# Partner-row modulation on ScalarE, attention end products on GpSimd, weight casts between the first groups, masks ahead of a batch's scores

### What is the reference?

```python
def modulate(x, shift, scale):
    return x * (1.0 + scale[:, None, :]) + shift[:, None, :]

# one layer; x (4, 8192, 1024) float32, 4 heads of 2 x 64 (q, k) and 128 (v), D_FF 2816
mod = c_act @ w_ada[l] + b_ada[l]
sh1, sc1, g1, sh2, sc2, g2 = jnp.split(mod, 6, axis=-1)
h = modulate(x, sh1, sc1)
proj = h @ w_in[l]                                   # q, k, v | z, 2560 columns
a = diff_attention(q, k, v_a, lam)                   # causal: (softmax(q1 k1^T) - lam softmax(q2 k2^T)) v
a = rms_norm(a, subln_g[l]) * (1.0 - lam_init)       # over the 128 values of a head
u, vs = jnp.split(jax.nn.gelu(z), 2, axis=-1)
g_out = spatial_gating(u, vs, ...)                   # u * (W_s layer_norm(vs) + b) in chunks of 128 rows
mixed = jnp.concatenate([a, g_out], axis=-1) @ w_out[l]
x = layer_norm(DEEPNORM_ALPHA * x + (1.0 + g1)[:, None, :] * mixed, ln1_g[l], ln1_b[l])
h = modulate(x, sh2, sc2)
f = (jax.nn.silu(h @ w_gate[l]) * (h @ w_up[l])) @ w_down[l]
x = layer_norm(DEEPNORM_ALPHA * x + (1.0 + g2)[:, None, :] * f, ln2_g[l], ln2_b[l])
```

### What does the change do?

It has five parts. (1) The x steps of partner rows (t=1) are done by ScalarE as an activation with scale and bias; those of own rows stay on VectorE, and each side has its own semaphore. (2) ScalarE casts four of the ten half tiles of w_in at its start; casts 4 to 7 stand behind the k groups of own rows of slot 0, casts 8 and 9 behind two v groups. (3) The two products, the subtraction and the square at a run's end go from VectorE to GpSimd (epb); reduce, normalisation and copies stay on VectorE. (4) The mask products of both pairs of a batch come ahead of all its scores. (5) At the end the load of the last slot's mixed rows for heads 0 to 2 and its w_out groups come earlier, and the last head's transposed rows are copied straight into mixT. A second buffer for b_ada rows is added.

```diff
     for h in range(4):
-        out += two("k", j, 0, h) + zn1[h:h + 1]
+        out += two("k", j, 0, h) + zn1[h:h + 1] + ([("wc", 4 + h)] if j == 0 else [])
     out += [("kst", j, 0)]
     for tb in range(4):
-        out += two("v", j, 1, tb) + zn2[tb:tb + 1]
+        out += two("v", j, 1, tb) + zn2[tb:tb + 1] + ([("wc", 8 + tb)] if j == 0 and tb < 2 else [])
...
-    order += [("tail",)] + d[0] + [("epb", last, 3, 1), ("epc", last, 3, 1), ("epd", last, 3, 1)] + d[1]
-    order += [("ep2", last, 3, 1), ("fin", last, 3), ("mst", last, 3), ("ml", last)] + d[2] + d[3] + stage_a(last) + d[4]
-    order += [("ln1b", last, 0), ("ln1b", last, 1)] + d[5] + [("ln1b", last, 2), ("ln1b", last, 3)]
+    order += [("tail",), ("ml", last)] + d[0] + [("epb", last, 3, 1), ("epc", last, 3, 1), ("epd", last, 3, 1)] + d[1]
+    order += [("ep2", last, 3, 1)] + d[2] + [("fin", last, 3)] + stage_a(last) + d[3] + [("ln1b", last, 0), ("ln1b", last, 1)]
+    order += d[4] + [("ln1b", last, 2), ("ln1b", last, 3)] + d[5]
...
@@ act_program
-            for s in range(10):
+            def wi_cast(s):
                 e.wait_ge(wst_ld[s % 2], 16 * (s // 2 + 1))
                 e.activation(out=W[WI_ORDER[s // 2]][:, 4 * (s % 2):4 * (s % 2) + 4, :], in_=wst[s % 2].rearrange("p (k n) -> p k n", k=4),
                              func=AF.Identity).then_inc(wi_rdy, 1)
+
+            for s in range(4):
+                wi_cast(s)
...
+                elif kind == "wc":
+                    wi_cast(step[1])
+                elif kind == "x" and step[2] == 1:
+                    j, t, kc = step[1:]
+                    if kc == 0:
+                        if j == 0:
+                            evacuated(e, ("mt", 0))
+                            evacuated(e, ("mt", 1))
+                        else:
+                            group_done(e, ("v", j - 1, 1, 3))
+                    e.wait_ge(x_ld[kc], 16 * (2 * j + 1))
+                    e.activation(out=hT[1][:, kc, :], in_=xst[kc], func=AF.Identity, bias=cols[:, 0, kc:kc + 1],
+                                 scale=cols[:, 1, kc:kc + 1]).then_inc(x_mod[1], 1)
@@ pe_program, scores
+                masks = [[(t,) + seen(n, 2 * pair + t) for t in range(2)] for pair in range(2)]
+                masks = [[x for x in pair if x[2] is not None] for pair in masks]
                 for pair in range(2):
                     g = 2 * n + pair
-                    after(e, p_rdy, g - 1)
...
+                    if masks[pair]:
+                        after(e, p_rdy, g - 1)
                     for m in range(2):
...
+                for pair in range(2):
+                    g = 2 * n + pair
+                    if not masks[pair]:
+                        after(e, p_rdy, g - 1)
@@ dve_program
-                elif kind == "epb":
-                    seq.settle(e)
-                    e.tensor_tensor(out=t2b[:, :, :], in0=Ocp[:, 2:4, 0:128], in1=rr.unsqueeze(2).to_broadcast([128, 2, 128]), op=ALU.mult)
-                    seq.link(e.tensor_tensor(out=dd[:, :, :], in0=Ocp[:, 0:2, 0:128],
-                                             in1=rr4[:, 0:2].unsqueeze(2).to_broadcast([128, 2, 128]), op=ALU.mult))
-                elif kind == "epc":
-                    seq.settle(e)
-                    seq.link(e.tensor_tensor(out=dd[:, :, :], in0=dd[:, :, :], in1=t2b[:, :, :], op=ALU.subtract))
-                    seq.settle(e)
-                    seq.link(e.tensor_tensor(out=t2b[:, :, :], in0=dd[:, :, :], in1=dd[:, :, :], op=ALU.mult))
                 elif kind == "epd":
-                    seq.settle(e)
+                    j, h, half = step[1:]
+                    e.wait_ge(ep_sq, 8 * j + 2 * h + half + 1)
                     seq.link(e.reduce_sum(out=ss2, in_=t2b[:, :, :], axis=AX.X))
...
+                    if k == 4 * NSLOT - 1:
+                        group_done(e, ("a", j - 1, 3, 1))
+                        e.tensor_copy(out=mixT[:, h, :], in_=psb[BANK[key]][:, 0:512]).then_inc(fev_d, 1)
+                        continue
@@ pool_program
+                elif kind == "epb":
+                    j, h, half = step[1:]
+                    k = 8 * j + 2 * h + half + 1
+                    e.wait_ge(ep_rr, k)
+                    after(e, atok_rdy, k - 1)
+                    e.tensor_tensor(out=t2b[:, :, :], in0=Ocp[:, 2:4, 0:128], in1=rr.unsqueeze(2).to_broadcast([128, 2, 128]), op=ALU.mult)
+                    seq.link(e.tensor_tensor(out=dd[:, :, :], in0=Ocp[:, 0:2, 0:128],
+                                             in1=rr4[:, 0:2].unsqueeze(2).to_broadcast([128, 2, 128]), op=ALU.mult))
+                    seq.settle(e)
+                    seq.link(e.tensor_tensor(out=dd[:, :, :], in0=dd[:, :, :], in1=t2b[:, :, :], op=ALU.subtract))
+                    seq.settle(e)
+                    e.tensor_tensor(out=t2b[:, :, :], in0=dd[:, :, :], in1=dd[:, :, :], op=ALU.mult).then_inc(ep_sq, 1)
```

More of the change, by code:

```diff
@@ L448, in build_nc @@
         Qst = b16(90240, 2048).rearrange("p (h n) -> p h n", h=4)
-        brow = f32(94336, 1024)
+        brow = [f32(94336, 1024), f32(143488, 1024)]
         wch = [f32(98432 + 4096 * i, 1024) for i in range(4)]
@@ L491, in build_nc @@
         wch_ld = [sem("wch_ld%d" % b) for b in range(4)]
-        brow_ld, mod_used, mod_acc, fold_rdy = sem("brow_ld"), sem("mod_used"), sem("mod_acc"), sem("fold_rdy")
+        brow_ld, mod_used, mod_acc, fold_rdy = [sem("brow_ld%d" % i) for i in range(2)], sem("mod_used"), sem("mod_acc"), sem("fold_rdy")
         f_mm, fev_a, fev_d = sem("f_mm"), sem("fev_a"), sem("fev_d")
         x_ld = [sem("x_ld%d" % k) for k in range(8)]
-        x_mod = sem("x_mod")
+        x_mod = [sem("x_mod%d" % t) for t in range(2)]
         kst_d, vst_d = [sem("kst_d%d" % t) for t in range(2)], [sem("vst_d%d" % t) for t in range(2)]
@@ L501, in build_nc @@
         s_rdy, p_rdy, pv_done, o_free = sem("s_rdy"), sem("p_rdy"), sem("pv_done"), sem("o_free")
+        ep_rr, ep_sq = sem("ep_rr"), sem("ep_sq")
         rms_ss, rms_rs, atok_rdy = sem("rms_ss"), sem("rms_rs"), sem("atok_rdy")
@@ L554, in x_load @@
                 pos = tau + 1 if tau % 2 == 0 else tau - 1
-                after(e, x_mod, 8 * (tau - 1) + kc + 1)
+                if tau > 0:
+                    e.wait_ge(x_mod[tau % 2], 8 * ((tau - 1) // 2) + kc + 1)
                 e.dma_start(out=xst[kc], in_=xT[pos, :, kc * 512:(kc + 1) * 512]).then_inc(x_ld[kc], 16)
@@ L596, in sp_program @@
                 chunk_load(q)
-            e.dma_start(out=brow[0:1, :], in_=b_ada[0:1, 0:1024]).then_inc(brow_ld, 16)
+            for i in range(2):
+                e.dma_start(out=brow[i][0:1, :], in_=b_ada[0:1, PARTS[i] * 1024:PARTS[i] * 1024 + 1024]).then_inc(brow_ld[i], 16)
             n_mst = 0
@@ L614, in sp_program @@
                         wi_load(3)
-                    if step[2] == 0 and step[1] > 0:
-                        e.wait_ge(mod_acc, step[1])
-                        e.dma_start(out=brow[0:1, :], in_=b_ada[0:1, PARTS[step[1]] * 1024:PARTS[step[1]] * 1024 + 1024]).then_inc(brow_ld, 16)
+                    i = step[1]
+                    if step[2] == 0 and i > 1:
+                        e.wait_ge(mod_acc, i - 1)
+                        e.dma_start(out=brow[i % 2][0:1, :], in_=b_ada[0:1, PARTS[i] * 1024:PARTS[i] * 1024 + 1024]).then_inc(brow_ld[i % 2], 16)
                 elif kind == "x":
@@ L667, in sp_program @@
                     group_done(e, ("zu", NSLOT - 1, 3))
-                    e.wait_ge(x_mod, 128)
+                    for t in range(2):
+                        e.wait_ge(x_mod[t], 64)
                     for i in range(2):
@@ L686, in sp_program @@
                     group_done(e, ("a", j - 1, 3, 1))
+                    nh = 3 if j == NSLOT - 1 else 4
                     for b in range(2):
-                        e.wait_ge(mst_d[b], 32 * (j + 1))
-                    e.dma_start(out=mixT[:, 0:4, :], in_=mixs[j, :, 0:4, :]).then_inc(mix_ld, 16)
+                        e.wait_ge(mst_d[b], 32 * j + 16 * ((nh + 1 - b) // 2))
+                    e.dma_start(out=mixT[:, 0:nh, :], in_=mixs[j, :, 0:nh, :]).then_inc(mix_ld, 16)
                     e.wait_ge(gost_d, 16 * (j + 1))
@@ L718, in scores @@
                     e.wait_ge(q_ld[j % 2], 16 * (j // 2 + 1))
+                masks = [[(t,) + seen(n, 2 * pair + t) for t in range(2)] for pair in range(2)]
+                masks = [[x for x in pair if x[2] is not None] for pair in masks]
                 for pair in range(2):
                     g = 2 * n + pair
-                    after(e, p_rdy, g - 1)
-                    edges = [(t,) + seen(n, 2 * pair + t) for t in range(2)]
-                    masks = [(t, tb, mask) for t, tb, mask in edges if mask is not None]
-                    bank = [ps[2 * (g % 2) + m] for m in range(2)]
+                    if masks[pair]:
+                        after(e, p_rdy, g - 1)
                     for m in range(2):
-                        for t, tb, mask in masks:
```

(46 more changed lines are left out.)

### What does the profiler show before the change?

The page is one execution under the profiler, slowest core; times in us unless marked ns, Lnnn a source line. Parts: engine busy times, 40 slices in busy tenths (PEclk is TensorE's granted clock), DMA queues, the critical chain, the costliest instruction groups (busy, mean ns, idle before and its releaser), DMA issues.

```text
span 2639.5 us, 56450 instructions; the slowest of 8 cores (2629.1 to 2639.5 us)
## 1 busy us (share of the span) xinstructions
PE 2403.4 (91%) x20428; PEld 1339.8 (51%) x20428; DVE 1301.6 (49%) x2634; ACT 1290.8 (49%) x1453; POOL 526.5 (20%) x392
## 2 busy tenths in 40 slices
PE   2588899999998899999999999999999999999896
PEld 1244455555554555555555555555555555555442
DVE  4265775674576445345445434444433344343564
ACT  1224455555555555555555545555555555554010
POOL 0021230221222130014005100500320050033054
PEclk9799999999999899999999999999999999999898
DMA  8857889979646545345553655554464455445342
GB/s 242 232 164 158 186 192 207 228 177 221 170 133 218 203 146 171 131 170 187 173 175 130 217 163 176 172 187 158 158 215 157 156 176 186 154 155 181 123 167 83
DMA packets 179925, 461.74 MB, mean 175 GB/s; under 512 B 17478, under 2 KB 55110, under 8 KB 159948
## 3 DMA queue, kind: packets, MB, share of 16 engines
q1 hardware_dynamic: 103052, 303.44, 36.0%
q10 hardware_dynamic: 73728, 135.30, 17.1%
q0 software_dynamic: 2880, 19.40, 5.8%
HBM read 431.20 MB, written 65.67 MB: 188 GB/s over the span
## 4 chain that ended last, share of the span: by engine, by line
PE 75%; DVE 10%; issue 5%; DMA 4%; ACT 3%; POOL 1%; SPq 1%; ACTq 1%; DVEq 0%; POOLq 0%
PE pst L870 22%; PE pst L751 16%; PE pst L881 11%; PE pst L733 9%; PE pst L851 3%; PE pst L803 3%; PE pst L810 2%; PE pst L817 2%; PE pst L831 2%; ACT PT L923 2%; PE pst L824 2%; DMA Kr<-KTs 1%; DMA R<-w_ada 1%; PE pst L858 1%; DMA R<-w_in 1%
## 5 line engine op out<-in xcount | busy, mean ns | idle before, releaser
L923 ACT ACTIVATE PT<-pst 128x1024 bf16<-128x1024 f32 x1088 | 1053.5, 1024 | 685.4 <-PE pst L733 683.6
L870 PE MATMUL pst<-R 128*128 128x512 bf16 x2816 | 652.1, 380 | 27.2 <-DVE R L1195 14.5
L751 PE MATMUL pst<-Vr,PT 128*128 128x129 bf16 x8448 | 581.1, 221 | 4.8 <-DVE Ocp L1119 4.3
L751 PEld LDWEIGHTS pst<-Vr,PT 128*128 128x128 bf16 x8448 | 486.3, 98 | 121.0 <-issue 120.6
L870 PEld LDWEIGHTS pst<-R 128*128 128x128 bf16 x2816 | 264.8, 98 | 311.9 <-issue 41.4
L733 PE MATMUL pst<-QT,Kr 64*128 64x256 bf16 x4352 | 354.3, 274 | 18.9 <-ACT PT L923 17.9
L881 PE MATMUL pst<-R 128*128 128x512 bf16 x1408 | 327.3, 382 | 2.5 <-DVE R L1203 2.0
L733 PEld LDWEIGHTS pst<-QT,Kr 64*128 64x128 bf16 x4352 | 161.6, 94 | 237.9 <-issue 211.6
L1195 DVE SCALAR_TENSOR_TENSOR R<-R,pst 128x512 f32<-128x512 f32 x176 | 120.9, 687 | 324.2 <-ACT R L982 324.0
L982 ACT ACTIVATE R<-pst 128x512 f32<-128x512 f32 x176 | 105.3, 598 | 240.9 <-PE pst L870 235.2
L1203 DVE SCALAR_TENSOR_TENSOR R<-R,pst 128x512 bf16<-128x512 f32 x176 | 121.0, 688 | 201.2 <-PE pst L870 199.5
(11 more groups left out here) (109 smaller groups left out, 2075.5 us busy)
## 6 DMA issues: line engine op xcount, KB each, us to landing
Vr<-Vs ACTq DMA_DIRECT2D x256, 260.0 KB, 5.2
Kr<-KTs ACTq DMA_DIRECT2D x256, 256.0 KB, 4.4
R<-wg_b SPq DMA_DIRECT2D x40, 1024.0 KB, 7.5
R<-wu_b SPq DMA_DIRECT2D x40, 1024.0 KB, 7.9
R<-xT SPq DMA_DIRECT2D x128, 256.0 KB, 11.6
R<-wd_b SPq DMA_DIRECT2D x32, 1024.0 KB, 8.1
R<-w_ada SPq DMA_DIRECT2D x48, 512.0 KB, 10.2
R<-wo_b SPq DMA_DIRECT2D x16, 1024.0 KB, 8.2
```

Of the source, the lines that this page charges most:

```text
L751: ins = e.matmul(out=Oacc(m, tb), lhsT=PT[n % 2][:, pair, m, t, tb * 128:(tb + 1) * 128], rhs=Vr[r][:, (starts[pair] + t) % 8, 0:129], sta ...
L870: ins = e.matmul(out=bk, lhsT=tile_of(wk, j, fg)[:, kc, fl * 128:(fl + 1) * 128], rhs=hT2[:, kc, :], start=(kc == 0), stop=(kc == 7))
L923: e.activation(out=dst, in_=src, func=AF.Exp, scale=0.125).then_inc(p_rdy, 1)
```

### What were the times without the change?

| | before |
|---|---|
| time, median of 3 (lowest to highest) | 2640.45 us (2635.7 to 2640.95) |
| the profiled execution's own time | 2641.09 us |
| its span, slowest core (all cores) | 2639.5 us (2629.1 to 2639.5) |
| PE busy, whole span | 2403.4 us (91%) |
| DVE, ACT, POOL busy | 1301.6, 1290.8, 526.5 us |
| PE busy in 0 to 150 us | 3.54 + 28.94 + 37.83 us |
| PE busy in 150 to 250 us | 38.59 + 41.62 us |
| PE busy in 250 to 500 us | 223.87 us; DVE 173.29, ACT 134.06, POOL 61.77 |
| PE busy in 500 to 1000 us | 462.82 us; DVE 271.67, ACT 279.14, POOL 104.09 |
| PE busy in 1000 to 2000 us | 483.96 + 488.60 us |
| PE busy in 2450 to 2550 us | 44.50 + 47.98 us |

### What happened to the run time?

Change in run time: +0.43%.

| | before | after |
|---|---|---|
| time, median of 7 | 2637.57 us | 2649.69 us |
| ratio, 95% interval | | 1.0043 (1.0029 to 1.0057) |
| the profiled execution's own time | 2641.09 us | 2648.76 us |
| spans of the eight cores in it | 2629.1 to 2639.5 us | 2630.6 to 2647.2 us |
| TensorE busy, slowest core | 2403.4 us | 2392.6 us |

The kernel became slower by 0.43%, some 11 us, although VectorE lost 152 us of work and TensorE has no more to do. So the question is which waits were added, and where. In some executions of every kernel the cores of one die or both show a lower granted clock and take longer; the medians here are of all executions, the ratios and the profiled executions of the others.

A forecast was written before the change was run, and what follows sets the result against it. The prediction took TensorE to bound the kernel, busy 2403 of 2640 us, with only its idle time to win. Start 4, chain -5, VectorE's relief 18, exps -4 and tail 5 made 18 us less: 2622 us, between 2602 and 2642.

The forecast's parts named there:

- VectorE's relief: Middle: VectorE loses some 170 us of work, so TensorE's waits for banks that VectorE empties fall by perhaps 18 us.
- a longer chain: Middle: the chain of a run's end grows by about 1 us, costing perhaps 5 us at slot 0's eight short runs.
- The case named as the way to a slower kernel: Run ends: GpSimd reaches products late, VectorE waiting holds TensorE's two spare banks; near 2652 us, slower given chance 0.12.
- the two reasons that the prediction gave: Start: slot 0's x moves behind a cast, to about 65.8 us; ScalarE modulates slot 1's x before emptying q banks.
- The exps: Middle: ScalarE gains about 38 us of work, and its later exps take back 4 us.
- the masks: Middle: the changed order of the mask products is worth nothing.
- The start: Before attention: TensorE's 26 us wait for a k bank goes, but little comes back; 4 us won.
- The tail: End: earlier last-slot normalisation mostly removes the 6.8 us transpose wait, and a last-head store and load go; 5 us won.

### Why was the prediction wrong?

The forecast was 18 us faster (2622 us, 2602 to 2642); the change made the kernel 0.43% slower (1.0043, 1.0029 to 1.0057), 2649.69 against 2637.57 us.

**The main cause.** The end products (two multiplications, a subtraction and a square at the end of each of the 64 runs) now sit in GpSimd's program order behind its long steps, and VectorE's reduction waits for them in VectorE's program order. The wait moved on to TensorE, which has only two PSUM banks for the woven gate, up and down groups. With the products alone put back on VectorE the kernel took 2629.55 us, 20 us less. With the products left on GpSimd, and only its residual and output steps (operations of 2.35 us) ordered behind them at nine run ends, it took 2633.8 us, 16 us less. The second shows that it is the place in the queue that costs most: GpSimd's arithmetic is the same in both. The order also decides beside which of VectorE's operations the long steps run, and the two effects were not taken apart.

**The step that failed: VectorE's relief counted as a gain of 18 us, and VectorE's wait for GpSimd's result priced at 5 us.** The prediction took TensorE's waits for VectorE to shrink with VectorE's work. VectorE did lose 152 us of busy time. But against the 137.6 us of products that left it, 132.4 us came back as idle time ahead of the reduction. VectorE, waiting for a result in the middle of its list, was as closed to TensorE's banks as when it computed: TensorE's waits at the gate banks did not fall by a part of the 18 us, they rose from 14.5 to 22.3 us. Put as a balance by the last exp, the products on GpSimd cost 18.3 us (11.4 behind the kernel before with them, 6.9 ahead without), where the sum had 18 won and 5 lost for all relief of VectorE and a longer chain.

The relief itself was not worthless. With GpSimd's long steps ordered behind the products, TensorE's waits at the gate banks were 11.3 us, and between exps 440 and 600 that kernel gained 8.9 us on the kernel before, against 1.2 with the products on VectorE. By the last exp the gain was down to 3.6 us, after one loss of 5 us at a run end where the displaced steps ran beside VectorE's.

**Where the cost of the longer chain was placed.** The prediction expected the chain to hurt in slot 0, where runs are one or two batches long, and priced it from the durations of four operations. There it gained: by the end of slot 0 the changed kernel was 4.3 us ahead, and 0.3 us behind with the products on VectorE. The cost came after it. About 10 us fell between exps 24 and 440 (against the kernel with the products back: 4.6 us ahead at exp 24, 5.5 behind at exp 440), where GpSimd also normalises the gating values, and about 13 between exps 440 and 1087, where it has the residual steps. The durations were right (2.73 us for the four, forecast 2.8); what was missing is the time that the first of them waits for the engine. The case named as the way to a slower kernel (near 2652 us), products that GpSimd reaches late behind its 2.4 us operations, is what happened, though not at every run: VectorE waited at 36 of the 64. A slower kernel had a chance of 0.12 in all, and this case no term in the sum. The trace of the kernel before showed its condition: at the run end near 1678 us GpSimd's long steps ran back to back from 1670.9 to 1683.1 us.

**The x of partner rows on ScalarE: a relief of VectorE that is worth nothing.** Its move took 34 us off VectorE. With x put back alone the kernel took 2652.16 us, no better than the 2649.69; with x and products both back 2631.22 us, against 2629.55 with products back alone. At the start it costs 6 to 8 us (the first exp comes 2.4 us behind the kernel before, 5.5 us ahead with x on VectorE; 2.7 behind and 3.2 ahead where the products are on VectorE), for the two reasons that the prediction gave: modulation behind the fourth cast, and q banks that are emptied behind slot 1's x. With the products on GpSimd all but 2 us of it is earned back by exp 200.

**The exps: the wait rose, but not by the x.** The prediction set 4 us aside for exps that come later by ScalarE's added work, and gave the masks nothing. TensorE's wait at the scores for ScalarE's exps did rise, from 17.9 to 25.2 us (17.1 to 18.4 on the eight cores before). But it is 24.6 us with x put back and 24.6 us with x and products put back, and on none of the eight cores of either kernel under 24.4. So ScalarE's x is not its source; something that all these kernels keep is. The mask products ahead of the scores change just what TensorE waits for there, and are the likely source, which is argued and not shown.

**The start.** The prediction counted 4 us won from the removed wait of 26 us for a k bank. At the first exp the changed kernel was 2.4 us behind (single cores between 7 ahead and 6 behind). The shape was right, the size not: the modulation of x starts at 64.1 us instead of 57.9 (65.8 had been forecast), TensorE's first k group at 65.0 instead of 58.6 us, and 9.34 us are lost before the zu groups.

**The tail: right in size, in part by luck.** From the last exp to the end of the span the changed kernel is 5.7 us shorter (11.4 behind, then 5.8), where 5 us were forecast. The wait at the transposes is 1.4 us instead of 6.8, as forecast. But the earlier end also met a load of w_down that had not landed: TensorE waits 3.3 to 5.6 us for it on every core, where it did not before, and nothing in the forecast stood for that.

**What stays open.** The 10 us between exps 24 and 440 were not taken apart by a run between the longer chain and the queue; the reordering of GpSimd's steps touched only slots 4 to 7. The trace shows that the queue has a part in them: 6.4 of the 10 us fall between exps 24 and 40 (at about 248 to 285 us), and from 245 to 310 us VectorE waits four times for the square, 15.0 us in all. At one of these run ends the products begin 9.7 us after their input is ready, behind gating steps for which GpSimd itself first stood idle. The mask products ahead of the scores, the second b_ada buffer and the tail were never run alone; together with the casts they leave the kernel at 2631.22 us, ratio 0.997 (0.9957 to 0.9983), faster than before by 0.3%.

### What carries over to other kernels?

When work moves from a busy engine to an idle one, don't take the work's duration for the gain: look at what the idle engine is doing at the moments when the work becomes ready, and at what stands next in the list of the engine that will wait for it. If the receiver has long operations in its program order, put the short, urgent ones ahead of them, or put the consumer's step a batch later (the first was run here, the second not). In this kernel mean load said nothing: before the change GpSimd was busy for 20% of the span.

### What did the runs show of the hardware?

A VectorE product with two inputs in SBUF took 0.42 us where GpSimd was idle and 2.38 to 2.57 us where GpSimd ran its 128x1024 float32 operations of 2.35 us back to back; in the kernel with products back on VectorE:

```profile
1671.03 2.56 DVE L1155 TENSOR_TENSOR dd<-Ocp,small 128x256 f32<-128x256 f32 x1
1673.70 2.39 DVE L1159 TENSOR_TENSOR dd<-dd,t2b 128x256 f32<-128x256 f32 x1
1676.19 0.42 DVE L1161 TENSOR_TENSOR t2b<-dd 128x256 f32<-128x256 f32 x1
```

GpSimd's operations there ended at 1673.3 and 1675.8, near the ends of the two long ones here (1673.6 and 1676.1), and VectorE's steps with an input in PSUM kept their 0.69 us beside them. This fits the Trainium skill, page "SBUF — State Buffer", section "SBUF: two separate sides": a VectorE operation with two SBUF inputs and a GpSimd operation that reads SBUF lock each other out of a shared port pair, whichever starts first, for a whole instruction.

The kernel before paid this too. Its four operations at a run's end took 137.6 us at 64 run ends; at 0.42 us each they would have taken 107.5, so some 30 us of them is time beside GpSimd, an estimate. How much of the changed kernel's time the sharing costs was not measured alone.
